# Early stages of an encoder layer in two waves of tokens instead of one pass

## The diff under test

The early stages run twice, first for tokens 0 to 255 (wave one, those whose expert rows are gathered) and then for tokens 256 to 639 (wave two). The weights of these 114 units are streamed and split once for each wave. Some q, k, v units of wave two stand between the stages of wave one, among them beside its LayerNorm. Attention of wave one has 4 head tasks for a pair of heads and that of wave two 6, in place of 10; its score buffers are three instead of two. ScalarE makes the high parts and GpSimd the low parts, by halves, in almost all units. Gather steps are dealt from the 22nd q, k, v unit of wave two on: 1.9 for each such unit, 2.25 for a gate unit, 1.75 for a projection or output unit, and 1 for each unit beside the gate matrix; the rest are spread over the late units as before. The rows lie in the space of wave one's inputs, and the gate matrix is built from 16 one-hot columns at a time ahead instead of 32. On all engines the early stages are written out, not looped.

```diff
-WAVES = ((0, N1), (N1, N2))
-HALF = T // 2
-NB = T // P
+COLS = (slice(0, N1), slice(N1, T))
+WN = (N1, N2)
+WB = (N1 // P, N2 // P)
...
-FIRST = 12
-AHEAD = 8
+AHEAD = 4
...
+FILL_PROJ, FILL_OUT, FILL_LN = 2, 3, 6
+
+ORDER = ([(0, U_QKV + m) for m in range(N_QKV)] + [(0, U_GATE + m) for m in range(N_GATE)]
+         + [(1, U_QKV + m) for m in range(FILL_PROJ)] + [(0, U_PROJ + m) for m in range(N_PROJ)]
+         + [(1, U_QKV + m) for m in range(FILL_PROJ, FILL_OUT)] + [(0, U_OUT + m) for m in range(N_OUT)]
+         + [(1, U_QKV + m) for m in range(FILL_OUT, FILL_LN)] + [(0, U_QUERY + m) for m in range(N_QUERY)]
+         + [(1, U_QKV + m) for m in range(FILL_LN, N_QKV)] + [(1, u) for u in range(U_GATE, UNITS)])
+POS = {x: p for p, x in enumerate(ORDER)}
+NPOS = len(ORDER)
+P_PEER = POS[1, U_PEER]
+P_LATE = P_PEER + N_EARLY
...
+GATHER_FROM = 21
+BEFORE = ([(POS[1, U_QKV + m], 1.9) for m in range(GATHER_FROM, N_QKV)]
+          + [(POS[1, U_GATE + m], 2.25) for m in range(N_GATE)]
+          + [(POS[1, U_PROJ + m], 1.75) for m in range(N_PROJ + N_OUT)]
+          + [(P_PEER + TAIL + m, 1) for m in range(N_EARLY - TAIL)])
+P_FIRST = BEFORE[0][0]
...
+HEADS = ([(0, 0), (1, 0), (0, "sample"), (1, "sample")], [(0, 1), (1, 1), (0, 2), (1, 2), (0, 3), (1, 3)])
+LAG_T, LAG_V = 2, 3
...
+            def low(p, h):
+
+                s, part = p % 2, HALVES[h]
+                if p in POOL_HIGH:
+                    pool.wait_ge(raw_half[s][h], 16 * (p // 2) + 16)
+                    if p >= 2:
+                        pool.wait_ge((half_read, unit_done)[h], p - 1)
+                    pool.sem_inc(pool_apart, 1)
+                    pool.tensor_scalar(w_hi[s][:, part], raw[s][:, part], 1.0, 0.0, ALU.mult, ALU.add).then_inc(hi_pool, 1)
+                    pool.wait_ge(hi_pool, 2 * (len([x for x in POOL_HIGH if x < p])) + h + 1)
+                else:
+                    pool.wait_ge(hi_late, N_HIGH[p] + h + 1)
                 pool.tensor_tensor(w_lo[s][:, part], raw[s][:, part], w_hi[s][:, part].bitcast(f32), ALU.subtract) \
                     .then_inc((low_first, split_done)[h], 1)
...
+            for p in range(-2, NPOS):
+                if p == P_FIRST:
+                    pool.wait_ge(idx_ready, 1)
+                    pool.wait_ge(nat_ready, 2)
+                    for n in range(ROWS):
+                        fetch(n)
+                steps = STEPS[p] if p >= 0 else []
+                first = (len(steps) + 1) // 2
+                for h, part in enumerate((steps[:first], steps[first:])):
+                    if p + 2 < NPOS:
+                        low(p + 2, h)
                     for n in part:
                         if n == STEP_NORM:
...
-            def k_step(s, k, dst, k_first, k_last, phase):
-                    for h in range(2):
-                        last = pe.matmul(acc(dst, h), a[s][:, P * k:P * k + P], b[h][:, k, :],
...
+            def k_step(w, p, k, out, k_first, k_last, ready=None):
+                if ready is not None:
+                    pe.wait_ge(mv_ready[w], KT_N * ready + k + 1)
+                s = p % 2
                 for n, (a, b) in enumerate(((w_hi, mv_hi), (w_hi, mv_lo), (w_lo, mv_hi))):
+                    last = pe.matmul(out, a[s][:, P * k:P * k + P], b[w][:, k, :],
+                                     start=(k == k_first and n == 0), stop=(k == k_last and n == 2))
+                if k == KT_N // 2 - 1:
+                    last.then_inc(half_read, 1)
+                elif k == KT_N - 1:
+                    last.then_inc(unit_done, 1)
...
+            def half_wait(p, k):
+                if k == 0:
+                    pe.wait_ge(low_first, p + 1)
+                elif k == KT_N // 2:
+                    pe.wait_ge(split_done, p + 1)
...
+            for m in range(N_QKV):
+                qkv(0, m)
+            pe.wait_ge(const_in, 64)
+            attention(0)
+            for m in range(FILL_PROJ):
+                qkv(1, m)
+            proj(0)
+            for m in range(FILL_PROJ, FILL_OUT):
+                qkv(1, m)
+            out(0)
+            def beside_norm(m):
+                def step(k):
+                    n = KT_N * (m - FILL_OUT) + k
+                    if n == 5:
+                        pe.wait_ge(lsum_done[0], 1 + N_OUT)
+                        norm_sum(0, 0, lsum[0])
+                    elif n >= 8 and n % 2 == 0 and (n - 8) // 2 < KT_N:
+                        norm_square(0, 0, (n - 8) // 2)
+                return step
+            for m in range(FILL_OUT, FILL_LN):
+                qkv(1, m, beside_norm(m))
+            query(0)
+            def last_scores(k):
+                if k == 3:
+                    key_scores(0, N_QUERY - 1)
+            qkv(1, FILL_LN, last_scores)
+            pe.wait_ge(q_evac[0], N_QUERY)
+            pe.wait_ge(sc_taken[0], N_QUERY)
             natural(1)
+            qkv(1, FILL_LN + 1)
             pe.wait_ge(hb_taken, 1)
             natural(0)
+            for m in range(FILL_LN + 2, N_QKV):
+                qkv(1, m)
+            attention(1)
+            proj(1)
+            out(1)
+            pe.wait_ge(lsum_done[1], 1 + N_OUT)
+            norm_sum(1, 1, lsum[1])
+            for k in range(KT_N):
+                norm_square(1, 1, k)
+            query(1)
+            key_scores(1, N_QUERY - 1)
...
+            def high(p, h):
+
+                s = p % 2
+                if p >= NPOS or p in POOL_HIGH:
+                    return
+                act.wait_ge(raw_half[s][h], 16 * (p // 2) + 16)
+                act.wait_ge((half_read, unit_done)[h], p - 1)
+                act.activation(w_hi[s][:, HALVES[h]], raw[s][:, HALVES[h]], ACT.Copy).then_inc(hi_late, 1)
...
+            def qkv(w, m):
+                p = POS[w, U_QKV + m]
+                serve(p)
+                high(p + 2, 0)
+                evacuate(w, m, m % 2, p, qkv_evac[w])
+                store_part(w, m, pt_out[m], (qkv_evac[w], m + 1))
+                high(p + 2, 1)
```

More of the change, by code:

```diff
@@ L34 @@
 ROWS = 4
-FIRST = 12
-NORM_AT = 7
 GATE_UNITS = 2
 GATE_Q = N2 // 4
-AHEAD = 8
[L44 to L82, removed]
+AHEAD = 4
+NORM_AT = 7
 N_QKV, N_GATE, N_PROJ, N_OUT, N_QUERY = 34, 32, 16, 16, 16
@@ new lines, with deal @@
+ROOM = [r - 2 for r in ROOM[:EG]] + ROOM[EG:-3] + [0] * 3
+COST, COST_NORM = 2, 12
+GATHER_FROM = 21
[4 more added lines that the diff above has]
+P_FIRST = BEFORE[0][0]
+def deal():
+    steps = [[] for _ in range(NPOS)]
+    n, want = 0, 0
+    for p, rate in BEFORE:
+        want += rate
+        while n < int(want):
+            steps[p].append(n)
+            n += 1
+    todo = [(m, COST_NORM if m == STEP_NORM else COST) for m in range(n, STEP_END) if not STEP_NORM < m < STEP_B_U]
+    scale = sum(ROOM) / sum(c for _, c in todo)
+    done, slot, room = 0, 0, ROOM[0]
+    for m, c in todo:
+        while room < (done + c / 2) * scale:
+            slot += 1
+            room += ROOM[slot]
+        steps[P_LATE + slot].append(m)
+        done += c
+    return steps
@@ new lines, with is_u, column, arrivals @@
+STEPS = deal()
+P_LAST = max(p for p, s in enumerate(STEPS) if s)
+def is_u(n):
+    return n < STEP_A_V or STEP_B_U <= n < STEP_B_V
+def column(n):
+    return n % PICKS if n < STEP_NORM else (n - STEP_B_U) % PICKS
+def arrivals(n):
+    return n // ROWS + 1
+HEADS = ([(0, 0), (1, 0), (0, "sample"), (1, "sample")], [(0, 1), (1, 1), (0, 2), (1, 2), (0, 3), (1, 3)])
+NS = [len(h) for h in HEADS]
+A_STEPS = [2 * PAIRS * n for n in NS]
+A_BASE = (0, A_STEPS[0])
+SLOTS = [n // N_GATE for n in A_STEPS]
@@ new lines, with width, extra, turns @@
+QUOTA = ([8, 8], [5, 5, 6])
+LAG_T, LAG_V = 2, 3
+def width(w, j, i):
+    if i == "sample":
+        return 2 * P
+    return P * (i + 1) if j < PAIRS else P * min(i + 1, 2)
+def extra(w, g):
+    if g >= A_STEPS[w]:
+        return None
+    j, t = divmod(g, NS[w])
+    if t == 0 and j <= PAIRS:
+        return "v", j
+    if t == 1 and w == 0:
+        return "c", j
+    return None
+def turns():
+    use, n = [{}, {}], 0
+    for w in range(2):
+        for g in range(A_STEPS[w] + LAG_V):
+            if extra(w, g):
+                use[w][extra(w, g)] = n
+                n += 1
+            if LAG_T <= g < A_STEPS[w] + LAG_T:
+                use[w]["t", g - LAG_T] = n
+                n += 1
+    return use
@@ L205, in build @@
+        hb_t = rows_own[:, :]
+        rows_t = [sb_over(f"rows{s}", [P, D], f32, m1_at + 4 * D * s)[:, :] for s in range(ROWS)]
+        bn_s, bn_mv, rstd_n = ln_n[:, 0:24].rearrange("p (c s) -> p c s", c=4), ln_n[:, 24:26], ln_n[:, 26:27]
         act_t = [W2[:, N2 * s:N2 * s + N2] for s in (0, 1, 6, 7)]
@@ L438, in fetch @@
                 elif n in (STEP_END, STEP_END + 1):
-                    norm_row(n - STEP_END, STEP_END)
-                elif n < STEP_END and n != STEP_NORM + 3:
+                    norm_row(n, n - STEP_END)
+                elif n < STEP_END:
                     gather(n)
-            def position(k):
```

(229 more changed lines are left out.)

1735 lines of the change are left out of this document (784 added, 951 removed).

## What the kernel has to compute

```python
p = x @ w_in                       # q, k, v of mixers A and B, gates A and B
yA = band_attention(...)           # own chunk of 64 + 8 previous chunks, relative bias
yB = band_attention(...)           # own chunk + 2 previous chunks, 2 KV heads, ALiBi, sinks
m  = sigmoid(gA) * (yA @ w_proj_a) + sigmoid(gB) * (yB @ w_proj_b)
h  = layer_norm(alpha * x + m @ w_out)
# PEER: 8 heads x top 16 of 128^2 one-neuron experts for each token
q  = (h @ w_query).reshape(n, 8, 2, 128)
v1, i1 = top_k(q[:, :, 0] @ sub_keys_1.T, 16)
v2, i2 = top_k(q[:, :, 1] @ sub_keys_2.T, 16)
sc, ci = top_k(v1[..., :, None] + v2[..., None, :], 16)
w  = softmax(sc) * gelu(u_table[experts] . h)
y  = layer_norm(alpha * h + sum(w * v_table[experts]))
```

## Baseline

| | before |
|---|---|
| time, median of 3 (lowest to highest) | 4469.66 us (4464.35 to 4473.18) |
| the profiled execution's own span | 4456.8 us |
| TensorE busy | 4282.4 us, 96% |
| VectorE, GpSimd, ScalarE busy | 2839.1, 2672.1, 1376.0 us |
| DMA | 1083.82 MB, mean 243 GB/s |
| software queue (gathers, mainly) / weight queue | 544.24 / 391.16 MB |
| chain that ended last | PE 66%, DVE 18%, DMA 6%, issue 5%, POOL 3% |

### Its profile

How to read it: one execution, slowest core, us unless ns; L and a number is a source line. 1 busy time by engine, 2 the same in 40 slices (tenths; PEclk the granted TensorE clock), 3 DMA queues, 4 the chain that set the end, 5 groups by cost and what they waited for, 6 DMA issues and landing times.

```text
span 4456.8 us, 71381 instructions
## 1 busy us (share of the span) xinstructions
PE 4282.4 (96%) x26508; PEld 4120.7 (92%) x26508; DVE 2839.1 (64%) x4233; ACT 1376.0 (31%) x2750; POOL 2672.1 (60%) x1665
## 2 busy tenths in 40 slices
PE   8999999999989999799899999999999999999998
PEld 8999888878879999699899999999999999999997
DVE  1000133444442231699997899898997988988988
ACT  1000122222221110311386434343443443443444
POOL 5444322222324545244776778778887888888884
PEclk9999999999999999999999999999999999999999
DMA  5222233222233323112489999999999999999995
GB/s 202 99 102 98 96 119 128 104 81 81 78 119 122 116 90 99 38 66 76 145 276 320 382 376 398 374 372 409 416 405 377 412 418 411 417 411 416 418 418 241
DMA packets 269138, 1083.82 MB, mean 243 GB/s; under 512 B 24560, under 2 KB 90224, under 8 KB 185328
## 3 DMA queue, kind: packets, MB, share of 16 engines
q0 software_dynamic: 74736, 544.24, 29.8%
q1 hardware_dynamic: 89568, 391.16, 23.6%
q10 hardware_dynamic: 104736, 147.39, 9.7%
HBM read 1020.44 MB, written 67.63 MB: 244 GB/s over the span
## 4 chain that ended last, share of the span: by engine, by line
PE 66%; DVE 18%; DMA 6%; issue 5%; POOL 3%; ACT 1%; ACTq 0%; DVEq 0%; POOLq 0%
PE banks L497 30%; PE banks L741 15%; PE banks L675 11%; DVE work L1499 3%; DVE work L1462 2%; DVE banks L1465 2%; POOL w_lo L383 2%; PE banks L729 2%; DMA work<-in_u_rows,idx_all 2%; PE banks L566 2%; PE banks L528 2%; DMA work<-in_v_rows,idx_all 1%; POOL work L411 1%; PE banks L536 1%; DVE work L1371 1%
## 5 line engine op out<-in xcount | busy, mean ns | idle before, releaser
L383 POOL TENSOR_TENSOR w_lo<-w_raw,w_hi 128x1024 fp32r<-128x1024 f32 x472 | 1140.7, 2417 | 243.5 <-ACT w_hi L1057 229.6
L389 POOL TENSOR_SCALAR w_hi<-w_raw 128x2048 fp32r<-128x2048 f32 x134 | 289.6, 2161 | 1326.8 <-PE banks L497 1252.3
L497 PE MATMUL banks<-mv_hi,w_hi 128*128 128x256 f32 x3648 | 863.2, 318 | 62.9 <-DVE mv_lo L1203 35.4
L497 PE MATMUL banks<-mv_lo,w_hi 128*128 128x256 f32 x3648 | 835.8, 310 | 0.0
L497 PE MATMUL banks<-mv_hi,w_lo 128*128 128x256 f32 x3648 | 835.3, 310 | 0.0
L497 PEld LDWEIGHTS banks<-mv_hi,w_hi 128*128 128x128 f32 x3648 | 652.1, 189 | 127.1 <-issue 85.9
L741 PE MATMUL banks<-mv_hi,w_hi 128*128 128x384 f32 x2048 | 693.2, 338 | 43.5 <-ACT part_t L1116 22.1
L393 POOL TENSOR_TENSOR w_lo<-w_raw,w_hi 128x512 fp32r<-128x512 f32 x536 | 721.0, 1377 | 11.2
L675 PE MATMUL banks<-mv_hi,w_hi 128*128 128x384 f32 x2048 | 694.0, 339 | 4.6 <-ACTq L1083 2.0
L741 PE MATMUL banks<-mv_lo,w_hi 128*128 128x384 f32 x2048 | 690.3, 337 | 0.0
L741 PE MATMUL banks<-mv_hi,w_lo 128*128 128x384 f32 x2048 | 690.3, 337 | 0.0
(11 more groups left out here) (166 smaller groups left out, 5319.5 us busy)
## 6 DMA issues: line engine op xcount, KB each, us to landing
w_raw<-in_wstream SPq DMA_DIRECT2D x472, 512.0 KB, 7.9
w_raw<-in_wstream SPq DMA_DIRECT2D x134, 1024.0 KB, 4.8
gate_matrix<-work ACTq DMA_DIRECT2D x12, 2048.0 KB, 9.0
work<-gate_matrix ACTq DMA_DIRECT2D x32, 768.0 KB, 9.0
out_p<-work ACTq DMA_DIRECT2D x34, 320.0 KB, 2.2
work<-out_p ACTq DMA_DIRECT2D x34, 320.0 KB, 3.4
gate_scratch<-work ACTq DMA_DIRECT2D x32, 320.0 KB, 2.2
work<-gate_scratch ACTq DMA_DIRECT2D x16, 640.0 KB, 4.0
```

What stands on the lines that cost most here:

```text
L383: pool.tensor_tensor(w_lo[s][:, part], raw[s][:, part], w_hi[s][:, part].bitcast(f32), ALU.subtract) \
L389: pool.tensor_scalar(w_hi[s][:, :], raw[s][:, :], 1.0, 0.0, ALU.mult, ALU.add).then_inc(hi_done, 1)
L497: last = pe.matmul(acc(dst, h), a[s][:, P * k:P * k + P], b[h][:, k, :], start=(k == k_first and n == 0), stop=(k == k_last and n == 2))
```

## Expected

TensorE was taken to bound the kernel nearly everywhere, with gains only where it falls short of its matmul rate: 4469.66 - 10 - 20 - 35 + 5, about 4410 us, range 4340 to 4480.

## Measured

Change in run time: -0.74%.

| | before | after |
|---|---|---|
| time, median | 4467.01 us | 4435.61 us (4433.86 to 4437.97) |
| ratio to before, 95% interval | | 0.9926 [0.9912, 0.9940] |
| the profiled execution's own span | 4456.8 us | 4433.8 us |
| weight queue | 391.16 MB | 510.72 MB |

The change makes the kernel 0.74% faster, 31 us. The page of the kernel after: busy time by engine, then from its 40 slices the DMA's share in tenths and rate.

A forecast was written before the change was run, and what follows sets the result against it.

The forecast's parts named there:

- The late term: From 2451 to 3120 us, 42 us lost; about 164 of 512 gather steps move ahead, so 35 us back.
- The start: First stretch, 21 us lost while all tokens come in; two fifths wanted first takes 10 us back.
- LayerNorm: Around LayerNorm, 41 us lost; wave two's projections cover wave one's part and wave two's rest is shorter: 20 us back.
- Hand-overs: Between stages, more hand-overs whose stores and reloads come twice: 5 us lost.
- The rival: Second weight split doesn't hide: 114 units each 1.3 us over, 148 us, time about 4560 us; chance of slower 0.17.

## Afterwards

### Why the prediction was right, and where its terms were off

**Outcome and main cause.** The kernel went from 4467.0 to 4435.6 us, against a forecast of 4410 us with a range of 4340 to 4480. That is 31 us gained for 60 forecast. The gain comes from the gather steps that now run ahead of the late expert stage. That stage fell from 2031.1 to 1987.7 us for the same 11330 matmuls, and with the gathers dealt late again, the two waves kept, it took 2037.0 us and the kernel 4466.5 us, which is 0.9986 [0.9971, 1.0000] of before. So the direction and the main term were right for the reason given. The rest of the sum was not: the forecast took 25 us back ahead of the late stage, where 19 us more were spent. The range, 140 us wide, took that in.

**What held up the late stage.** Late, DMA was 98% busy, and VectorE had no slack: of 2031 us it was busy 1794 and waited 185 for gathered rows. TensorE waited there 21.4 us for the low parts that VectorE makes of its inputs, in one order with the gather steps, and 22.1 us for results that ScalarE had to take away first; ScalarE in turn waited 82 us for VectorE. After the change, with 345 late gather steps for 498, VectorE waits for no row and TensorE for no low part. With about half the gathers left out of the kernel before, and VectorE's work kept, the late stage took 1992.7 us and the kernel 4426.4 us, with the kernel before at 4470.6 us beside it. With VectorE's work on the rows halved, and all transfers kept, they took 2009.5 and 4434.8 us, with 4469.6 us beside it. So either relief alone gives back most of the loss; the two don't add up, and which weighs more is not shown, because the two ratios, 0.9905 and 0.9913, have overlapping intervals. The Trainium skill's page "DMA: Bandwidth & Descriptors", section "Queues, rings and completion order", says that a DMA engine takes turns between its queues packet by packet. The traces agree in so far as weights on their own queue landed in 4.4 us instead of 7.9 once half the gathers were gone; the turns themselves no run here shows.

**The late term was sound, a little small.** It put the loss at 42 us and took 35 us back from about three tenths fewer late gather steps. The stage gave 43.4 us, of which the moved gathers make 49.3 against two waves without them; both are differences of single traces. Of the 43.4 us, 30 are idle time of TensorE (46.6 to 16.3 us) and 13 are busy time for the same work (1984.5 to 1971.4 us); the granted clock there went from 0.99 to 1.00, near its upper level in both.

**What the gathers cost where they went was not in the sum.** Beside wave two's attention, projection and output they make everything up to the last gate matrix matmul 18.5 us longer (2409.5 us against 2391.0 with the gathers late). About 7.5 us of that come before attention's first values matmul, where the store of q, k and v took 19.4 us on the chain with DMA at 100%. The forecast counted moved transfers as free.

**The start had the wrong sign.** The forecast took 10 us back because only two fifths of the tokens are wanted first. Instead 98 matmuls of 256 columns (12 us of work) ran in the first 40 us, where 143 of both widths (21 us) had run, so 9 us more were lost. ScalarE now makes the high part of weights, and ahead of that its queue issued the bias table transfers from 13.6 to 35 us. With these spread over later units, 741 matmuls instead of 672 ran in the first 111 us, which gives the 9 us back; the kernel took 4427.1 us, with a ratio to before of 0.9905 [0.9880, 0.9929] that overlaps the change's 0.9926 [0.9912, 0.9940]. The forecast looked at what has to be loaded and not at what stands in the queue of the engine that took over the split.

**LayerNorm gave almost nothing.** The forecast took 20 us back because projections of wave two would cover wave one's LayerNorm. From the last output matmul to the last query matmul the kernel before took 300.7 us, 76 us more than its projections need by themselves. After, the same stretches of the two waves take 146.2 and 178.2 us, with three units of wave two in the first, and 29 and 45 us of that are not projections' own time: 74 us together. Wave one's is not covered. The sums of LayerNorm stretch the three units from 25 to 32 us, and then TensorE stands still:

```profile
839.73 0.55 PE L515 MATMUL banks<-mv_hi,w_hi 128*128 128x256 f32 x1 [8.76 <-issue]
```

```profile
837.28 4.67 POOL L443 TENSOR_TENSOR w_lo<-w_raw,w_hi 128x1024 fp32r<-128x1024 f32 x2 [18.00 <-ACT w_hi L888]
```

These are the first query matmul and GpSimd's low parts of that unit's weights, with the idle time before them. GpSimd waited 18 us for the high part, and ScalarE made that only at 836.2 us, because in its program the high part of that unit comes after half of LayerNorm's outputs. It is the fault of the start again: work that stands ahead in ScalarE's queue. No run moves it.

**Hand-overs were put at 5 us, and can't be told apart.** With the gathers late, the two waves reach the last gate matrix matmul at 2391.0 us, 2390.3 before. In that balance the first q, k and v stage costs 16 us (38 us beyond its matmuls' own time for 22), LayerNorm and query give back about 2, and attention gives back 15: from the end of that stage to the first matmul behind attention it took 355 and 459 us in the two waves, and 829 us in one pass. The forecast had no term for attention. It now runs in other tasks and with a third score buffer, and no run undoes that alone, so the cause stays open. All else comes to about 3 us by difference.

**The rival did not come about.** It had GpSimd run 1.3 us over in each unit of wave one, 148 us in all, by adding a wait for ScalarE to each low half. In wave one alone TensorE ran 836 matmuls in 100 us, 5.7 us for a unit, with GpSimd 79% busy, and in the whole kernel TensorE waited 16 us for low parts, 8.7 of them in one wait at the start. The wait was GpSimd's slack, not a price. The Trainium skill's page "Perfetto Trace Analysis", section "Identifying the Most-Contended Engine", warns that matmul busy time says little on how near TensorE is to its peak. The traces agree: from 2451 to 3120 us of the kernel before, TensorE was idle for 28 of 669 us, but the 3618 matmuls that ran there are 42 us short of the rate of the late stretch without idle time.

### What to carry to other kernels

Moving transfers out of a stretch that DMA saturates has a price at the new place: count both, and look there for the stores and reloads that the chain runs through. When work passes to another engine, read what already stands in that engine's queue, DMA issues included, ahead of each piece that another engine waits for: here that cost 9 us at the start and 9 us behind LayerNorm. Work that is to cover a wait covers it only as long as it lasts, and only if what comes next is ready by then. A wait of a helper engine for its producer is a price only if the engine behind it waits as well.

### What the runs showed of the hardware that was not expected

A gather of 64 partitions saves little DMA time over one of 128. For the same 284 MB, gathers of 64 partitions took 25.5% of the DMA engines' time, and about half as many gathers of 128 took 16.5%. Over all packets of the queue that is 0.255 x 16 x 4659.9 us / 42992 = 0.44 us each, against 0.298 x 16 x 4456.8 / 74736 = 0.28 us with all gathers full. The rows landed later, not sooner (10.8 us for 9.3).

Issuing a DMA from ScalarE's queue mostly took 0.3 to 0.7 us in the kernel after. But two issues in the first 30 us, with DMA at 95%, held the queue for 5.8 and 8.7 us, and two at 1148 us, where the 75 us around them have DMA at 100%, for 4.2 and 3.7 us.
